# A mixer's output projection taken from one fp32 matmul to three fp32r matmuls on split operands

### What does this kernel compute?

```python
for l in range(DEPTH):                                   # DEPTH = 2
    h = rms_norm(x, g_pre_mix[l]) * (1.0 + scale_m) + shift_m
    proj = h @ w_in[l] + b_in[l]
    q, k, v, u = jnp.split(proj, [...], axis=-1)
    ...
    attn_out = sliding_window_attention_with_sinks(q, k, v, sinks[l])   # 512 tokens x 512
    pool_out = causal_pool_mixer(u, pool_w[l], pool_scale[l])           # 512 tokens x 512
    mix = jnp.concatenate([attn_out, pool_out], axis=-1) @ w_out[l]     # 1024 x 1024
    x = x + gate_m * rms_norm(mix, g_post_mix[l])
    h = rms_norm(x, g_pre_ffn[l]) * (1.0 + scale_f) + shift_f
    f = (jax.nn.silu(h @ w_gate[l]) * (h @ w_up[l])) @ w_down[l]
    x = x + gate_f * rms_norm(f, g_post_ffn[l])
```

### Which lines change?

The output projection becomes a split product. Its weights are split piece by piece (two feature blocks x 512 columns, eight pieces a layer): ScalarE writes `hi` into free space, VectorE writes `lo` over the raw weights. The attention's output is evicted as its `hi` part, with VectorE subtracting it from the same PSUM bank for `lo`, so that the next block's `attend` also waits for VectorE. The pooled features are evicted whole into `pool_raw`, copied to `hi` by ScalarE after the first block's attention, and `lo` is written in place by VectorE behind `normalise(3)`. The attention mask `window` moves to another place and is loaded by a DMA of its own, once a layer. Semaphores are merged or renamed. Hunks that only rename or change a count are left out.

```diff
@@ -136,7 +136,8 @@
 
 PIECE = 1024
 IN_TILES = T * IN_UNITS
-IN_PIECES = 4 * IN_UNITS
+IN_PIECES = 4 * (IN_UNITS + OUT_UNITS)
+MIX_HI = IN_PIECES + POOL_G
 
 
 ONEHOTS, RANKS, FIRST_AT, FIRST_ENTRY, AT, ENTRIES, TABLE, X_LIST, Y_LIST = 1, 2, 3, 6, 9, 10, 12, 13, 14
@@ -181,7 +182,7 @@
         pool[:, g, 0] = here / np.float32(w) - (s == t)
         pool[:, g, 1] = (s - P > t - w) / np.float32(w)
         pool[:, g, 2] = here / np.minimum(t + 1.0, w).astype(np.float32) - (s == t)
-    c["mixer"] = np.concatenate([window, pool.reshape(P, -1)], 1)
+    c["window"], c["mixer"] = window, np.ascontiguousarray(pool.reshape(P, -1))
     inv = (np.float32(500000.0) ** (-np.arange(0, 16, 2, dtype=np.float32) / 16)).astype(np.float32)
     c["inv1"] = np.broadcast_to(inv, (P, ROT_HALF)).copy()
@@ -309,9 +310,9 @@
         full_row = view(arena, norm_at + 3 * D, (KD, P))
         sig = view(arena, norm_at, (2, 2, 512))
         region = top[0]
-        mixer = take(2 * P + POOL_G * 3 * P)
-        window = mixer[:, 0:2 * P]
-        poolm = mixer[:, 2 * P:].rearrange("p (a b c) -> p a b c", a=POOL_G, b=3)
+        mixer = take(POOL_G * 3 * P)
+        poolm = mixer.rearrange("p (a b c) -> p a b c", a=POOL_G, b=3)
+        top[0] = region + 3 * S + S // 2
         b_in = take(IN_W)
         gate_vec = take(2, 512)
         assert top[0] <= region + KD * S
@@ -331,6 +332,9 @@
         pieces_at = top[0]
         take(2, PIECE)
         mix_lo = [view_r(actT_at + 12 * S + h * 4 * S, (4, S)) for h in range(2)]
+        window = view(arena, pieces_at + 4 * max(IN_WIDTHS), (2 * P,))
+        pool_raw = view(arena, region + 4 * S, (4, S))
+        out_hi = [view_r(actT_at + 2 * S * u, (2, 512)) for u in range(8)]
         IN_HI_AT = (actT_at + 20 * S, top[0], pieces_at, pieces_at + 2 * max(IN_WIDTHS))
         take(2 * max(IN_WIDTHS))
@@ -345,6 +349,11 @@
             w, n = IN_WIDTHS[c], UNIT_AT["in", l, c] % RING
             at = n * SLOT + 2 * w * q
             return view(arena, at, (2, w)), view_r(IN_HI_AT[q], (2, w)), view_r(at, (2, w))
+
+        def out_half(l, c, q):
+            at = UNIT_AT["out", l, c] % RING * SLOT + 2 * 512 * q
+            return view(arena, at, (2, 512)), out_hi[4 * c + q], view_r(at, (2, 512))
+
         def in_bank(c, i):
 
             return 2 * i + c if c < IN_UNITS - 1 else 0
...
@@ -766,6 +775,9 @@
                     with nc.allow_non_contiguous_dma("rows"):
                         pool.dma_start(dst, src).then_inc(sem("layer_in"), 16)
 
+            def mixer_window():
+                pool.dma_start(window, K["window"]).then_inc(sem("layer_in"), 16)
+
             def second_consts():
 
                 with nc.allow_non_contiguous_dma("small loads"):
@@ -794,7 +806,7 @@
 
             def gates(l):
                 pool.wait_ge(sem("mod_taken"), MOD_GROUPS.index((GATES, l)) + 2)
-                pool.wait_ge(sem("layer_in"), 64 * (l + 1))
+                pool.wait_ge(sem("layer_in"), 80 * (l + 1))
                 C.link(g.tensor_tensor(gate_row, mod_row[:, GATES], gate_vec[:, 0], ALU.add))
                 C.settle()
                 g.tensor_tensor(gate_row, gate_row, gate_vec[:, 1], ALU.mult).then_inc(sem("gate_row"), 1)
@@ -803,6 +815,7 @@
                 pre_root(0, i)
             pool.wait_ge(sem("mod_mm"), MOD_PARTS - 1)
             mixer_consts(0)
+            mixer_window()
             for l in range(LAYERS):
                 gates(l)
                 for i in range(T):
@@ -820,6 +833,8 @@
                     if l + 1 < LAYERS:
                         pre_root(2 * l + 2, i)
                         pre_root(2 * l + 2, i + 1)
+                if l + 1 < LAYERS:
+                    mixer_window()
 
             pool.wait_ge(sem("x_ready"), x_done(LAYERS - 1, 1, T - 1))
             pool.dma_start(restart, K["restart"]).then_inc(sem("const_in"), 16)
...
@@ -1145,6 +1160,7 @@
                     pe.wait_ge(sem("probsT_ready"), 16 * l + (4 * n + 4))
                     if n:
                         pe.wait_ge(sem("attnT_ready"), 4 * l + n)
+                        pe.wait_ge(sem("mix_lo"), 8 * l + (n if n < 3 else POOL_G + n))
                     for h in range(HEADS):
                         v0 = HEADS * HD + KVH * HD + (h // GROUP) * HD
                         o = psum[64 * (h % 2):64 * (h % 2) + 64, 0, (h // 2) * P:(h // 2 + 1) * P]
@@ -1194,7 +1210,7 @@
                                      ).then_inc(sem("gate_mm"), 1)
 
                 pe.wait_ge(sem("attnT_ready"), 4 * l + 4)
-                w_halves = [need("out", l, c).rearrange("p (k n) -> p k n", k=KD) for c in range(OUT_UNITS)]
+                pe.wait_ge(sem("mix_lo"), 8 * l + POOL_G + T)
                 for i in range(T):
                     if i == 1:
                         pe.wait_ge(sem("col_ready"), 4 + l)
@@ -1202,8 +1218,12 @@
                         pe.wait_ge(sem("x_ready"), x_done(l, 0, i - 2))
                     for c in range(OUT_UNITS):
                         for k in range(KD):
-                            m = nc.tensor.matmul(bank(2 * (i % 2) + c), mixT[:, k, i * P:(i + 1) * P], w_halves[c][:, k],
-                                                 start=k == 0, stop=k == KD - 1)
+                            if i == 0 and k % 2 == 0:
+                                pe.wait_ge(sem("mixw_lo"), IN_PIECES * l + 4 * (IN_UNITS + c) + k // 2 + 1)
+                            _, hi, lo = out_half(l, c, k // 2)
+                            for m in product(bank(2 * (i % 2) + c), lambda h: hT_part(h, k)[:, i * P:(i + 1) * P],
+                                             lambda h: (hi, lo)[h][:, k % 2], k == 0, k == KD - 1):
+                                pass
                             if c == 1 and k == KD // 2 - 1 and i:
                                 if i >= 3:
                                     features_ready(2 * l + 1, i - 3)
...
@@ -1780,11 +1800,18 @@
                     nc.scalar.activation(qkT[c], bank(2 + c % 4), ACT.Copy).then_inc(sem("qkT_ready"), 1)
 
                 def take_pool():
-                    act.wait_ge(sem("layer_in"), 64 * l + 64)
+                    act.wait_ge(sem("layer_in"), 80 * l + 80)
                     for g in range(POOL_G):
                         act.wait_ge(sem("poolw_mm"), 4 * l + (g + 1))
-                        nc.scalar.activation(mixT[:, 4 + g], bank(4 + g % 2), ACT.Copy, scale=pscale[:, l, g:g + 1]
+                        if g >= 2:
+                            act.wait_ge(sem("gate_row"), l + 1)
+                        nc.scalar.activation(pool_raw[:, g], bank(4 + g % 2), ACT.Copy, scale=pscale[:, l, g:g + 1]
                                              ).then_inc(sem("poolT_ready"), 1)
+
+                def pool_hi():
+                    act.wait_ge(sem("poolT_ready"), 4 * l + 4)
+                    for g in range(POOL_G):
+                        nc.scalar.activation(hT_hi[1][:, g], pool_raw[:, g], ACT.Copy).then_inc(sem("mixw_hi"), 1)
 
                 def soft(n):
                     nk = 2 * P if n else P
@@ -1803,7 +1830,7 @@
                                              bank(2 + g % 2)[:, 0:2 * nk * P].rearrange("p (h b t) -> p h b t", h=2, b=nk),
                                              ACT.Copy).then_inc(sem("probsT_ready"), 1)
                     act.wait_ge(sem("attn_mm"), 4 * l + (n + 1))
-                    nc.scalar.activation(mixT[:, 0:4, n * P:(n + 1) * P],
+                    nc.scalar.activation(hT_hi[0][:, :, n * P:(n + 1) * P],
                                          bank(0).rearrange("p (k t) -> p k t", k=4), ACT.Copy
                                          ).then_inc(sem("attnT_ready"), 1)
@@ -1813,6 +1840,7 @@
                 soft(1)
                 take_pool()
                 take_probsT(0)
+                pool_hi()
                 take_probsT(1)
                 soft(2)
                 if l == 0:
@@ -1826,6 +1854,12 @@
                 if l == 0:
                     take_modulation(groups[2])
                 take_probsT(3)
+                for c in range(OUT_UNITS):
+                    n = UNIT_AT["out", l, c]
+                    act.wait_ge(ready[n % RING], loaded_at[n])
+                    for q in range(4):
+                        raw, hi, _ = out_half(l, c, q)
+                        nc.scalar.activation(hi, raw, ACT.Copy).then_inc(sem("mixw_hi"), 1)
                 for j in range(4):
                     act.wait_ge(sem("gate_mm"), 4 * l + j + 1)
                     m = nc.scalar.activation((gate_m, gate_f)[j // 2][:, 512 * (j % 2):512 * (j % 2) + 512], bank(4 + j), ACT.Copy)
...
@@ -2437,6 +2471,17 @@
                 def take_window(g):
                     dve.wait_ge(sem("pool_mm"), 4 * l + (g + 1))
                     v.tensor_copy(pooled[:, g % 2], bank(2 + g % 2)).then_inc(sem("pooled_ready"), 1)
+
+                def pool_lo(g):
+                    dve.wait_ge(sem("mixw_hi"), MIX_HI * l + 4 * IN_UNITS + g + 1)
```

(39 more changed lines are left out.)

### Where does the old version spend its time?

How to read it: one execution, slowest core, us unless ns; L and a number is a source line. 1 busy time by engine, 2 the same in 40 slices (tenths; PEclk the granted TensorE clock), 3 DMA queues, 4 the chain that set the end, 5 groups by cost and what they waited for, 6 DMA issues and landing times.

```text
span 2564.8 us, 27553 instructions
## 1 busy us (share of the span) xinstructions
PE 2396.8 (93%) x11230; PEld 1689.9 (66%) x11230; DVE 1015.5 (40%) x1652; ACT 813.4 (32%) x1200; POOL 159.7 (6%) x223
## 2 busy tenths in 40 slices
PE   7989999999999999999999999999999899998883
PEld 6745888888646888887777777776888433333221
DVE  4424222335523222547888884333335400000003
ACT  3333222234433222335666752224222111111101
POOL 1000000001000000000000000000002211111111
PEclk9999999999999999999999999999999999999997
DMA  9562222331534232224212223221324899999995
GB/s 347 221 247 91 93 92 76 130 120 62 211 118 131 93 95 66 89 81 116 61 42 67 82 81 100 78 66 46 91 95 185 323 405 407 391 416 416 416 406 210
DMA packets 215325, 439.97 MB, mean 172 GB/s; under 512 B 10109, under 2 KB 151597, under 8 KB 195233
## 3 DMA queue, kind: packets, MB, share of 16 engines
q1 hardware_dynamic: 205824, 417.42, 44.7%
q0 software_dynamic: 9376, 20.80, 2.3%
HBM read 433.45 MB, written 15.99 MB: 175 GB/s over the span
## 4 chain that ended last, share of the span: by engine, by line
PE 79%; DMA 7%; DVE 5%; ACT 4%; SPq 2%; issue 2%; POOL 0%; POOLq 0%; DVEq 0%; ACTq 0%
PE psum L950 54%; PE psum L1589 7%; DMA arena<-in_w 4%; PE psum L1205 4%; PE psum L1612 4%; PE psum L1350 1%; DMA arena<-in_ada_w 1%; PE psum L1378 1%; PE psum L1442 1%; SPq L681 1%; PE psum L981 1%; SPq L587 1%; PE psum L1370 1%; DMA arena<-x_rows,arena 1%; PE psum L1128 1%
## 5 line engine op out<-in xcount | busy, mean ns | idle before, releaser
L950 PE MATMUL psum<-split,split 128*128 128x512 f32 (+2 forms) x6432 | 1467.2, 389 | 7.0 <-ACT split L1689 2.1
L950 PEld LDWEIGHTS psum<-split,split 128*128 128x128 f32 x6432 | 1207.8, 189 | 245.8 <-issue 8.7
L2314 DVE TENSOR_TENSOR split<-arena,split 128x1024 fp32r<-128x1024 f32 x132 | 161.7, 1225 | 450.7 <-ACT split L1741 450.2
L1589 PE MATMUL psum<-arena 128*64 128x512 f32 x1184 | 271.5, 611 | 27.3 <-DMA arena<-in_w 26.6
L1741 ACT ACTIVATE split<-arena 128x1024 fp32r<-128x1024 f32 x132 | 139.8, 1059 | 485.6 <-PE psum L950 485.6
L1589 PEld LDWEIGHTS psum<-arena 128*64 128x64 f32 x1184 | 97.7, 141 | 195.3 <-issue 159.8
L3060 DVE TENSOR_TENSOR arena<-arena,psum 128x256 f32<-128x256 f32 x37 | 15.6, 421 | 436.5 <-ACT arena L2148 436.5
L1612 PE MATMUL psum<-arena 128*64 128x512 f32 x592 | 136.9, 603 | 21.0 <-issue 19.8
L1205 PE MATMUL psum<-arena 128*128 128x512 f32 x256 | 111.2, 592 | 0.0
L1612 PEld LDWEIGHTS psum<-arena 128*64 128x64 f32 x592 | 47.4, 138 | 86.7 <-issue 86.7
L2148 ACT ACTIVATE arena<-psum 128x256 f32<-128x256 f32 x37 | 14.2, 383 | 271.9 <-PE psum L1589 271.9
(11 more groups left out here) (372 smaller groups left out, 2114.2 us busy)
## 6 DMA issues: line engine op xcount, KB each, us to landing
arena<-in_w SPq DMA_DIRECT2D x93, 2048.0 KB, 24.7
arena<-in_w_in SPq DMA_DIRECT2D x56, 512.0 KB, 5.4
arena<-in_ada_w SPq DMA_DIRECT2D x24, 1024.0 KB, 8.3
arena<-in_ada_w SPq DMA_DIRECT2D x12, 2048.0 KB, 11.9
arena<-in_w_gate SPq DMA_DIRECT2D x22, 1024.0 KB, 5.5
arena<-in_w_up SPq DMA_DIRECT2D x22, 1024.0 KB, 8.0
arena<-in_w_down SPq DMA_DIRECT2D x12, 1536.0 KB, 6.4
arena<-in_w_in SPq DMA_DIRECT2D x16, 1024.0 KB, 6.4
```

The costliest lines, as they stand in the source:

```text
L950: m = nc.tensor.matmul(out, stationary(a), moving(b), start=start and n == 0, stop=stop and n == 2)
L1589: m = nc.tensor.matmul(psum[CAP * half:CAP * half + CAP, 2 + par], xsT[:, par, k % 4, CAP * (k // 4):CAP * (k // 4) + CAP], w13_half(pair, ...
L2314: v.tensor_tensor(mlp_pieces[mlp_at(p)][:, 1], mlp_raw(l, p)[1], mlp_pieces[mlp_at(p)][:, 0].bitcast(F32), ALU.subtract).then_inc(sem("mlp ...
```

### How long did it take before?

| | before |
|---|---|
| median of 3 runs | 2563.05 us (2559.06 to 2563.08) |
| the profiled execution, its own time | 2567.04 us |
| its span in the trace | 2564.8 us |
| granted TensorE clock, mean | 0.985 |
| TensorE busy (matmul) | 2396.8 us, 93% |
| VectorE busy | 1015.5 us, 40% |
| ScalarE busy | 813.4 us, 32% |
| GpSimd busy | 159.7 us, 6% |
| share of the chain that ended last: TensorE, DMA, VectorE, ScalarE | 79%, 7%, 5%, 4% |

### Did it help?

Run time went down by 0.78%.

| | before | after |
|---|---|---|
| median of 5 runs each | 2563.05 us (2559.06 to 2568.80) | 2543.86 us (2538.91 to 2545.84) |
| ratio, 95% interval | | 0.9922 (0.9911 to 0.9933) |
| profiled execution, its own time | 2567.04 us | 2545.84 us |
| its span in the trace | 2564.8 us | 2543.9 us |
| granted TensorE clock, mean | 0.985 | 0.983 |

The account below looks back on a forecast made before the run. TensorE was taken to bound the kernel through the output projection in both layers; 22.3 us saved in eight tiles less 0.5 us for a subtraction gave 21.8 us off, 2541 us, between 2537 and 2548.

Parts of the forecast that it names:

- A tile goes from 13.73 to 10.94 us, 22.3 us in all, all on the path: Output projection, both layers: 48 fp32r matmuls replace 16 fp32 a tile, 2.79 us less for each of eight tiles.
- The split pieces are ready ahead of TensorE: Output weights: first piece near 167, then one every 1.23 us; TensorE uses one in 1.37 us and should not wait.
- 1.5 us of slack are left before the transposes: First tile: row ready 6.7 us after its matmuls, transposes needing it come 8.2 us after, leaving 1.5 us.
- 0.5 us on the path beside the attention: Splits of attention and pooled features: mostly beside TensorE's work, 0.5 us exposed for VectorE's subtraction ahead of a mask.
- The sum: Whole kernel: 22.3 - 0.5 = 21.8 us off, giving 2541 us.
- The rival, splits exposed for 24 us: Splits not hidden, 12.1 us a layer: 24.2 us back against 22.3, 2565 us; chance 0.03 within 0.2%, 0.02 slower.

### Why was the prediction right?

The cause of the gain is the form of the matmuls. A step is one block of 128 features against 512 columns of weights, 16 of them a tile of 128 tokens. With the output projection as three fp32r matmuls a step a tile takes 10.9 us of TensorE, where one fp32 matmul a step took 13.73 us, and TensorE runs the four tiles of each layer with only short transposes between them. With every split kept but the fp32 matmuls put back, the stretch from the gate matmuls to the MLP was 68.17 and 68.16 us in the two layers, as before the change (68.17 twice), against 57.3 and 57.5 us in the changed kernel, and the time was 2561.2 us against 2563.3 before. At the end of the second layer's stretch the two traces were 0.07 us apart, so the other edits (the moved mask, the merged semaphores, the changed evictions) gave nothing up to there. On the precision of TensorE, the Trainium skill (FP8 and Floating Point Precision, TensorE Precision Notes) says that true fp32 takes four passes through the array. The traces are in line with that: one fp32 matmul of 512 columns took 24.03 / 28 = 0.858 us, 3.8 times the 0.227 us of one fp32r matmul.

- **A tile goes from 13.73 to 10.94 us, 22.3 us in all, all on the path.** Right: 10.90 us, 2.83 us less a tile. A fourth product a step added 28.8 us, one matmul's time for each of the 128 added, so the price of a matmul holds when work is added too. It also shows how narrow the gain is: four fp32r matmuls a step (14.53 us a tile) are slower than one fp32 matmul, at 4 x 0.227 = 0.91 us against 0.858.
- **The split pieces are ready ahead of TensorE.** Right. VectorE made a piece in 1.22 us and TensorE used one in 1.36, with two made while the gate matmuls ran; the last was ready at 173.84 us, the first tile ended at 178.4. (The prediction had the last near 177; its own rows give 175.3, the first piece at 166.7 and seven more at 1.23 us. It still came ahead of the tile's end.) With all of VectorE's subtractions left out the time did not change (2543.6 against 2543.9 us). The Trainium skill (VectorE: DVE Perf Modes, The TRN2 errata — SBUF-src ops pay a fixed extra latency per instruction) gives (N + 151) / 0.96 ns for an fp32 `tensor_tensor` add of N elements, which makes an estimate of 1224 ns for 1024; the trace has 1219 ns for a piece's subtraction.
- **1.5 us of slack are left before the transposes.** Right in kind, 1.3 us measured. The row is ready 6.7 us after its tile's matmuls, and TensorE comes to the transposes 8.1 us after them. With two products a step, where TensorE comes 2.7 us earlier, the slack is used up: TensorE waited 1.4 to 1.75 us a tile, and of 29 us of matmuls taken away the two stages gave up only 14.3 (the whole kernel 17.3).
- **0.5 us on the path beside the attention.** A guess from no row, and somewhat high. The subtraction ahead of the attention mask costs 0.23 us in the second layer. ScalarE's four copies of the pooled features (2.08 us) stand in the chain too, but take the place of a wait for TensorE: in both layers the step from the attention's matmuls to ScalarE's next copy is 2.70 us, where it was 2.55 in the first layer before the change, and there the wait for the weights behind it took that up.
- **What the prediction left out.** Behind the last tile, ScalarE has the features of tile 2 and the MLP's first piece to make before it can square the last row, and with a faster tile that queue is no longer empty: the square starts 0.5 us after the matmuls end (near 213.7), where it started 0.03 us after them before. From the last matmul of the projection to the MLP it is 11.1 and 11.3 us, against 10.6 before, so about 1.1 us of the 22.6 come back.
- **The sum.** The two stages save 10.85 + 10.65 = 21.5 us, against 21.8 forecast for the whole. That they come so close is partly luck: the tiles saved 0.3 us more than forecast, the 1.1 us behind the last tile weren't foreseen, and the 0.5 us put on the path lie outside the stages. The medians moved by 19.2 us, with an interval of 17 to 23. The two profiled executions differ by 20.9 us of span: 21.5 in the stages, 0.8 gained ahead of the first and 1.3 behind the second, and 2.7 lost between them, where the changed kernel took 488.4 us and the one before 485.7. Work explains little of that loss. The stretch took 485.6 us with every split kept and the fp32 matmuls put back, 483.9 without VectorE's subtractions, 486.6 with two products and 488.3 with four. Phases of low granted clock (below) account for these: the changed kernel and those with two and four products ran one in the second layer's attention, worth 2.5 to 2.7 us, and the changed kernel and the one with four products a second, at the start of the second layer's input projection, where 168 matmuls took 34.1 us against 32.7 in the others. The kernel before and the one with fp32 put back have one of their own, where 16 attention matmuls took 3.0 and 3.2 us against 2.0.
- **The rival, splits exposed for 24 us,** was priced from the right rows but needs that TensorE waits for every piece; with three products TensorE never waited for one.

### What carries over to other kernels?

A product moved from a slow form on TensorE to a fast form with extra preparation gave nearly its whole matmul time here because two things held, and both could be read beforehand: the preparation comes out of its engines faster than TensorE uses it (1.22 against 1.36 us a piece), and the chain of other engines between tiles is shorter than the new distance between them on TensorE (6.7 against 8.1 us). With one product less both were broken. The chain then cost most, 1.4 to 1.75 us of waiting a tile; the pieces, at 1.22 against 0.91 us, cost only 0.3 and 0.8 us a layer, since they had a head start. Price the fast form by a row of the same shape: three products took 20% off a tile's time on TensorE, four added 6%. Look also at the queue of the engine that finishes the stage, since a shorter stage meets work that used to be done by then (0.5 us here).

### What did the hardware show beyond the prediction?

The granted clock fell to its lower level, 1.2 GHz, in short phases that come in one kernel's trace and not in another's with the same instructions on TensorE in that stretch. TensorE's timeline in the second layer's attention, changed kernel:

```profile
687.49 7.07 PE L996 MATMUL psum<-arena 128*32 128x512 f32 x64
694.87 1.09 PE L1157 MATMUL psum<-arena 128*128 128x128 f32 x8 [0.30 <-DVE arena L2515]
697.37 1.87 PE L1157 MATMUL psum<-arena 128*128 128x128 f32 x8 [1.41 <-ACT arena L1829]
699.93 3.73 PE L1168 MATMUL psum<-arena 128*64 128x128 f32 x32 [0.69 <-ACT arena L1829]
```

The same instructions in the kernel without VectorE's subtractions for the split:

```profile
687.44 7.07 PE L996 MATMUL psum<-arena 128*32 128x512 f32 x64
694.65 1.09 PE L1157 MATMUL psum<-arena 128*128 128x128 f32 x8
697.15 1.14 PE L1157 MATMUL psum<-arena 128*128 128x128 f32 x8 [1.41 <-ACT arena L1827]
698.99 2.02 PE L1167 MATMUL psum<-arena 128*64 128x128 f32 x32 [0.69 <-ACT arena L1827]
```

What TensorE did before is alike to 0.3 us, pauses included, and yet 32 attention matmuls took 3.73 us in one and 2.02 us in the other. The granted clock of the stretch is the third number from the end (ahead of DMA share and GB/s), first in the changed kernel, then in the other:

```profile
696.00:704.00 8.00, 5.94 (x42) 5.21 (x43) 5.07 (x7) 3.30 (x9) 0.00 (x0) 0.60 1.06 385
```

```profile
698.00:704.00 6.00, 4.48 (x51) 3.52 (x49) 0.90 (x1) 3.64 (x7) 0.00 (x0) 1.00 1.06 373
```

A mean of 0.60 is mostly the lower level. Such phases are worth 1.4 to 2.7 us here, about a tenth of this change's gain. Whether the phase in the attention is chance isn't shown: each kernel has one trace, and all three that have both the fp32r products and VectorE's subtractions ran it (the 32 matmuls took 3.73 us with two, three and four products), while without the subtractions, or with fp32 matmuls, they took 2.02 us. The changed kernel also has one from 24 to 44 us (mean 0.74), after which TensorE is 2.4 us later than before the change; the kernel with fp32 matmuls put back, with the same instructions up to there, has none (1.00). It cost nothing by the start of the first stage: the wait for a weight transfer at 142 us was 1.6 us shorter, and behind it the clock was low for a while in the kernel before (mean 0.96 from 120 to 168 us) and not in the changed one (1.00).
